# Attention softmax: the subtraction of the maximum on GpSimd, the exponential at the evacuation of the transposed blocks

**Profiler page.** How to read it: one execution, slowest core, us unless ns; L and a number is a source line. 1 busy time by engine, 2 the same in 40 slices (tenths; PEclk the granted TensorE clock), 3 DMA queues, 4 the chain that set the end, 5 groups by cost and what they waited for, 6 DMA issues and landing times.

```text
span 1514.8 us, 24703 instructions
## 1 busy us (share of the span) xinstructions
PE 1443.0 (95%) x9753; PEld 1215.5 (80%) x9753; DVE 821.9 (54%) x1464; ACT 673.7 (44%) x1156; POOL 114.8 (8%) x166
## 2 busy tenths in 40 slices
PE   5999989999899999999999997999799999999997
PEld 4777767788789888878888986988779888888886
DVE  4378656777765542244347636676555552344443
ACT  5554525444554441134335435787644441134331
POOL 0100112323100000000000002111100000000000
PEclk8999999999999999999999998999999999999999
DMA  6222200001042332323331231000032332323321
GB/s 232 84 84 97 71 14 2 2 2 57 19 178 88 112 117 75 112 84 97 112 125 56 87 137 56 2 2 3 11 130 71 109 96 102 112 70 97 112 84 56
DMA packets 32607, 119.37 MB, mean 79 GB/s; under 512 B 3696, under 2 KB 3824, under 8 KB 32496
## 3 DMA queue, kind: packets, MB, share of 16 engines
q1 hardware_dynamic: 29808, 108.84, 22.0%
q10 hardware_dynamic: 2688, 8.98, 1.7%
HBM read 115.71 MB, written 2.10 MB: 78 GB/s over the span
## 4 chain that ended last, share of the span: by engine, by line
PE 86%; DVE 8%; ACT 3%; issue 1%; DMA 0%; ACTq 0%; DVEq 0%; POOL 0%; POOLq 0%
PE bank L339 22%; PE bank L341 22%; PE bank L340 22%; PE bank L2579 2%; PE bank L2594 2%; PE bank L1160 2%; PE bank L2563 1%; PE bank L2569 1%; PE bank L1142 1%; PE bank L2162 1%; PE bank L1106 1%; PE bank L1046 1%; PE bank L1150 1%; DVE ul_m L461 1%; DVE Ti L1529 1%
## 5 line engine op out<-in xcount | busy, mean ns | idle before, releaser
L332 DVE TENSOR_TENSOR wl_m<-ring,wh_m 128x1024 fp32r<-128x1024 f32 x124 | 152.0, 1226 | 157.8 <-ACT wh_m L324 156.0
L339 PE MATMUL bank<-uh_m,wh_m 128*128 128x512 f32 (+2 forms) x576 | 213.9, 371 | 4.0 <-DVE ul_m L461 2.1
L324 ACT ACTIVATE wh_m<-ring 128x1024 fp32r<-128x1024 f32 x124 | 131.6, 1061 | 192.1 <-PE bank L341 189.7
L341 PE MATMUL bank<-uh_m,wl_m 128*128 128x512 f32 (+2 forms) x576 | 213.3, 370 | 0.0
L340 PE MATMUL bank<-ul_m,wh_m 128*128 128x512 f32 (+2 forms) x576 | 213.3, 370 | 0.0
L339 PE MATMUL bank<-wh_m,hh 128*128 128x512 f32 x448 | 174.4, 389 | 0.0
L340 PE MATMUL bank<-wl_m,hh 128*128 128x512 f32 x448 | 174.3, 389 | 0.0
L341 PE MATMUL bank<-wh_m,hl 128*128 128x512 f32 x448 | 174.3, 389 | 0.0
L1960 DVE TENSOR_TENSOR hraw<-hraw 128x512 f32<-128x512 f32 x64 | 44.3, 692 | 159.3 <-ACT hraw L1916 159.1
L1916 ACT ACTIVATE hraw<-bank 128x512 f32<-128x512 f32 x64 | 38.4, 600 | 207.1 <-PE bank L341 207.1
L339 PEld LDWEIGHTS bank<-uh_m,wh_m 128*128 128x128 f32 x576 | 108.4, 188 | 22.9 <-DVE ul_m L461 3.0
(11 more groups left out here) (422 smaller groups left out, 2743.0 us busy)
## 6 DMA issues: line engine op xcount, KB each, us to landing
ring<-in_wstream_dram SPq DMA_DIRECT2D x200, 512.0 KB, 3.5
rowbuf<-in_rows_dram ACTq DMA_DIRECT2D x6, 512.0 KB, 3.8
xres<-in_x_dram SPq DMA_DIRECT2D x4, 512.0 KB, 6.8
xres<-in_x_dram ACTq DMA_DIRECT2D x1, 2048.0 KB, 10.0
out_dram<-xres ACTq DMA_DIRECT2D x4, 512.0 KB, 4.0
prerow<-in_rows_dram ACTq DMA_DIRECT2D x3, 512.0 KB, 5.1
con<-in_consts_dram SPq DMA_DIRECT2D x1, 873.5 KB, 13.5
par<-in_params_dram SPq DMA_DIRECT2D x1, 680.5 KB, 11.8
```

What stands on the lines that cost most here:

```text
L324: a.sig(a.e.activation(dn[2][:, c % RING, :], slot(c), ACT.Copy), sem("w_hi"), it * per + c + 1)
L332: v.sig(v.e.tensor_tensor(dn[3][:, c % RING, :], slot(c), dn[2][:, c % RING, :].bitcast(F32), ALU.subtract), sem("w_lo"), it * per + c + 1)
L339: pe.matmul(out, lh, rh, start=start, stop=False)
L341: return pe.matmul(out, ll, rh, start=False, stop=stop)
```

**Starting point.**

| what | value |
|---|---|
| time, median of 3 | 1519.2 us (1516.82 to 1519.42) |
| the profiled execution: span | 1514.8 us |
| TensorE busy in the span | 1443.0 us (95%) |
| VectorE, ScalarE, GpSimd busy | 821.9, 673.7, 114.8 us |
| 1000 to 1040 us (attention): TensorE, VectorE, ScalarE, GpSimd busy | 38.69, 31.34, 33.70, 7.06 us |
| mean granted TensorE clock, whole span | 0.984 |

**Reference program.**

```python
def masked_softmax(s, mask):
    s = jnp.where(mask, s.astype(jnp.float32), -jnp.inf)
    m = jnp.max(s, axis=-1, keepdims=True)
    ...
    e = jnp.where(mask, jnp.exp(s - m), 0.0)
    return e / jnp.maximum(jnp.sum(e, axis=-1, keepdims=True), 1e-30)
...
ss = jnp.einsum('bghqd,bgqkd->bghqk', qb, ksel, preferred_element_type=jnp.float32)
p_s = masked_softmax(ss, (kpos <= t[:, None])[:, :, None])
o_s = jnp.einsum('bghqk,bgqkd->bghqd', p_s, vsel)
...
o = gb[..., 0:1] * o_c + gb[..., 1:2] * o_s + gb[..., 2:3] * o_w
```

**Change tried.** GpSimd subtracts `nmax` from `pb` in place, TensorE transposes the differences, and ScalarE applies the exponential where it copied the transposed blocks before. GpSimd's addition to `yat` is issued two rounds later, behind the subtractions of the next round; the clearing of `yat` moves ahead of the barrier. VectorE's addition of the compressed branch moves from the end of its round to the next round, between the second and third maximum.

```diff
@@ prep_pool
+            used(g.e, chunk1(15))
+            g.e.memset(yat[:, :, :], 0.0)
@@ cmp_dve
                 e.tensor_tensor(pc[:, i], src, wg, ALU.mult).then_inc(sem("pc_done"), 1)
+
+        def oc_dve(v, g):
+            e = v.e
             if g in OC_AT:
...
@@ att_pool
-            e.memset(yat[:, :, :], 0.0)
+            def shift(n, i):
+                x = pbs[n % 2][:, part(i)]
+                e.wait_ge(sem("s_max"), NT * n + i + 1)
+                e.tensor_scalar(x, x, nmax[:, n % 2, i:i + 1], None, ALU.subtract).then_inc(sem("p_sb"), 1)
+
+            def add(n):
+                h, b = n // 2, n % 2
+                y = yat[:, :, h * HD:(h + 1) * HD]
+                e.wait_ge(sem("combined"), n + 1)
+                g.sig(e.tensor_tensor(y, y, om[:, b], ALU.add), sem("y_added"), n + 1)
+
+            for i in range(NT):
+                shift(0, i)
...
             for n in range(NG):
-                h, b = n // 2, n % 2
-                y = yat[:, :, h * HD:(h + 1) * HD]
-                e.wait_ge(sem("combined"), n + 1)
-                g.sig(e.tensor_tensor(y, y, om[:, b], ALU.add), sem("y_added"), n + 1)
+                if n + 1 < NG:
+                    for i in range(NT):
+                        shift(n + 1, i)
+                if n >= 2:
+                    add(n - 2)
+            add(NG - 2)
+            add(NG - 1)
@@ turned_out
-            eng.activation(pT[:, g % 2, at], turn_bank(g, i)[:, 0:w], ACT.Copy).then_inc(sem(event), 1)
+            eng.activation(pT[:, g % 2, at], turn_bank(g, i)[:, 0:w], ACT.Exp, scale=-1.0).then_inc(sem(event), 1)
@@ att_act
-            def exps(g, i):
-                x = pbs[g % 2][:, part(i)]
-                e.wait_ge(sem("s_max"), NT * g + i + 1)
-                e.activation(x, x, ACT.Exp, bias=nmax[:, g % 2, i:i + 1], scale=-1.0).then_inc(sem("p_sb"), 1)
-
-            for i in range(NT):
-                exps(0, i)
             for g in range(NG):
                 cmp_act(a, g)
-                turned_out(e, g, 1)
-                for i in range(NT):
-                    if i >= 2:
-                        turned_out(e, g, i)
-                    if g + 1 < NG:
-                        exps(g + 1, i)
+                for i in range(1, NT):
+                    turned_out(a.e, g, i)
@@ att_dve
                     if i == 1 and g >= 2:
+                        oc_dve(v, g - 1)
                         combine(g - 2)
```

More of the change, by code:

```diff
@@ L2634, in turned_out @@
             event = ("pT_first", "pT_second", "pT_third")[i - 1]
-            eng.activation(pT[:, g % 2, at], turn_bank(g, i)[:, 0:w], ACT.Copy).then_inc(sem(event), 1)
+            eng.activation(pT[:, g % 2, at], turn_bank(g, i)[:, 0:w], ACT.Exp, scale=-1.0).then_inc(sem(event), 1)
         def att_act(a):
-            e = a.e
-            def exps(g, i):
-                x = pbs[g % 2][:, part(i)]
-                e.wait_ge(sem("s_max"), NT * g + i + 1)
-                e.activation(x, x, ACT.Exp, bias=nmax[:, g % 2, i:i + 1], scale=-1.0).then_inc(sem("p_sb"), 1)
-            for i in range(NT):
-                exps(0, i)
             for g in range(NG):
                 cmp_act(a, g)
-                turned_out(e, g, 1)
-                for i in range(NT):
-                    if i >= 2:
-                        turned_out(e, g, i)
-                    if g + 1 < NG:
-                        exps(g + 1, i)
+                for i in range(1, NT):
+                    turned_out(a.e, g, i)
         def att_dve(v):
```

**Outcome.** Slower: a run takes 1.7% more time than it did.

The changed kernel is slower: 1546.1 us (median of 4, 1542.88 to 1547.29) against 1519.31 us measured beside it, a ratio of 1.0168 (95% interval 1.0151 to 1.0186), or about 27 us. The profiled execution's span is 1543.9 us against 1514.8 us, and nearly all of the difference lies in the attention stage. From the first score product to the first transpose of `yat` it took 147.8 us before (939.8 to 1087.6) and 175.1 us after (941.6 to 1116.7), 27.3 of the 29.1 us.

What follows compares the result with a forecast made beforehand. The prediction took TensorE to bound the attention stage, idling 3.5 us for ScalarE (2.7 us on evacuation, 0.8 us on exponentials). It expected about 2.7 us back: 1519.2 - 2.7 = 1516.5 us, range 1511 to 1524.

Steps and rivals of the forecast that it cites:

- the price of a subtraction on GpSimd: Attention stage: four subtractions, priced from one-input copies, about 2.1 us; with the addition GpSimd needs 2.8 us a round.
- The rival: Attention stage: GpSimd subtractions at two-input addition's price, round 4.9 us, 1534.7 us; slower by over 0.2%: chance 0.20.
- the five releases: Attention stage, strongest slower case: about 0.1 us to release each of five GpSimd instructions a round.
- What TensorE idled: Attention stage: TensorE waits for ScalarE 2.7 us on evacuation, 0.8 us on exponentials; about 2.7 of 3.5 us expected back.
- The moved compressed-branch addition: Attention stage: it delays the two larger maxima in eight rounds and may eat some of the 2.7 us gain.

**Why the prediction was wrong.**

The prediction was 1516.5 us, range 1511 to 1524; the time was 1546.1 us.

**The step that failed: the price of a subtraction on GpSimd.** The prediction took it from copies on the same engine, 0.37 us for 128 columns to 0.62 us for 512, made about 2.1 us of four, and with the addition 2.8 us a round, under the 4.4 us that TensorE needs. The four took 4.40 us on average, and 5.14 us with the addition. The main cause of the measured outcome is that GpSimd, with 5.06 us from round to round where nothing disturbs it, sets the pace in place of TensorE: outside the start of the stage and eight rounds with a step of the compressed branch it runs without waiting for anybody, and with its subtractions left out the kernel took 1515.7 us, a ratio of 0.9989 to before. GpSimd's work in a round (sum of the means of its instructions) sorts the runs:

| GpSimd in the attention rounds | its work in a round | first to last score product | time minus that of the kernel before, measured beside it |
|---|---|---|---|
| additions alone (before) | 0.73 us | 138.9 us | 0 |
| additions alone, exponential behind the transposes | 0.73 us | 137.5 us | -0.8 us |
| three of four subtractions | 3.53 us | 140.9 us | +3.2 us |
| four, as operations of two tensors | 3.75 us | 140.3 us | +2.9 us |
| four, of a constant | 4.80 us | 155.4 us | +17.6 us |
| four, of the maximum, addition of the compressed branch one maximum later | 5.11 us | 160.2 us | +24.9 us |
| four, of the maximum (the change) | 5.14 us | 165.0 us | +26.8 us |

Up to 3.75 us the work is hidden but for some 3 us of the time, which were not traced; from 4.80 us it sets the time. The bend lies between these two, which fits the prediction's 4.4 us for TensorE; only the work was put on the wrong side of it.

**The rival was the right story, and still too cheap.** The prediction's strongest way to a slower kernel had GpSimd set the pace, with each subtraction at the price of the two-input addition: 3.65 us for four, 0.73 us for the addition and 0.1 us to be released for each of the five, 4.9 us a round and 1534.7 us. The subtraction of one tensor and one number for each partition is dearer than that addition: 0.93 us against 0.73 us for the same 256 columns. No run shows the five releases: the subtractions follow one another without a gap, and only the first one of a round starts 0.09 us behind the addition. So the 4.9 us lie near the measured 5.06 us by two errors that partly cancel. The Trainium skill's page "GPSIMD Engine Reference", section "4.1 Engine selection", has it the other way round: it puts one-input work on GpSimd roughly at line rate and two-input work at about twice VectorE's time. If the subtraction counts as one-input work, copies were the right measure by that rule. Here the copies, 0.37 us for 128 and 0.62 us for 512 columns, give 0.64 ns a column and don't speak against it, but the subtraction does: 2.5 ns a column ((1.566 - 0.605) / 384) against 2.0 ns for the two-tensor form ((1.172 - 0.403) / 384). The measurement decides.

**What TensorE idled was seen rightly; the gain from it isn't shown.** The prediction counted 3.5 us of TensorE's waits on ScalarE, 2.7 us of them on the evacuation, and expected 2.7 us back. With the subtractions left out, 2.8 us of waits on the evacuation stayed, the waits on the exponentials were gone, and the stage of the profiled execution was 1.6 us shorter. The ratio's interval (0.9976 to 1.0002) holds no change as well as the 2.7 us. TensorE is the bound there, and relief of ScalarE is worth at most the waits that end with it.

**The moved compressed-branch addition** was to eat, by the prediction, at most some of the gain of 2.7 us. It took more in the trace: in eight rounds VectorE waits 0.8 us on average for GpSimd's addition, and GpSimd then 0.63 us for the maximum behind it, so these rounds take 5.72 us. With that step moved one maximum later, the first and last score product lay 4.8 us closer (the time, 1542.0 us, can't be told from 1546.1). It is a consequence of a GpSimd without slack: with the subtractions left out, no such wait is left.

**What to carry to other kernels.**

Price work moved to another engine with a row of the same operation and operand form on that engine; where the trace has none, give the range that its dearest neighbours allow, and ask on which side of the bound that range ends. An engine with 13 of 80 us busy looks free, but moving five instructions a round to it is a question of its sum against the round, and a sum above the bound is paid in every round. Relief of an engine that isn't the bound is worth no more than the waits on it that the bound engine shows.

**What the runs showed of the hardware.**

The form of an instruction decides its price on GpSimd: 128x512 took 0.62 us as a copy (two copies of the values `vx`; four other copies of this size took 0.86 us on average), 1.17 us as a difference of two tensors with the second repeated along the columns, and 1.57 us as a difference with one number for each partition. Reading that number isn't the reason; with a constant it was still 1.51 us.

GpSimd and VectorE hold each other up where VectorE reads two tensors from SBUF. In the changed kernel a 384-column subtraction that started while such a VectorE product ran took 1.78 us in place of 1.25 us. The 256-column subtraction that was under way when the product began took its usual 0.93 us (start us, us):

```profile
999.27 0.93 POOL L2554 TENSOR_SCALAR pb<-pb,nmax 128x256 f32<-128x256 f32 x1
...
999.62 1.22 DVE L2501 TENSOR_TENSOR sc_c<-sc_c,cst 128x1024 f32<-128x1024 f32 x1
...
1000.17 1.78 POOL L2554 TENSOR_SCALAR pb<-pb,nmax 128x384 f32<-128x384 f32 x1
```

The product took 1.22 us in the kernel before, too, so it lost nothing itself. Four rounds of the changed kernel are stretched so, by 0.45 to 0.53 us each, 2 of the 27 us.

The other way round, a VectorE product of four columns, 0.16 us as a rule, took up to 0.75 us when it started beside a GpSimd addition (first line: minimum, median, maximum ns; then start us, us):

```profile
L2681 DVE TENSOR_TENSOR rsc<-rsc,gat x32: 161/164/747, 958.5 to 1115.0; 128x4 f32<-128x4 f32 x32
...
1024.26 0.73 POOL L2560 TENSOR_TENSOR yat<-yat,om 128x256 f32<-128x256 f32 x1
...
1024.27 0.74 DVE L2681 TENSOR_TENSOR rsc<-rsc,gat 128x4 f32<-128x4 f32 x1
```

It ended with the addition, at about 1025.0 us. Nine of the 32 products took 0.34 us or more, and each of the nine ended within 0.03 us of the end of a GpSimd addition. Beside a GpSimd subtraction of one number for each partition they kept their 0.16 us, while two products of 32 columns that started right behind such a subtraction's start took 0.66 us in place of 0.19 us. What decides which instruction is held there stays open.

The Trainium skill's page "Advanced Engine Details and Errata", section "GPSIMD Details", says that the two engines share a read and a write interface and that VectorE instructions with two SBUF inputs conflict. The stretched rows agree; the four-column products beside a subtraction show no conflict.
